# Gate rows of the second token group beside the output projection, the weights' low parts shared by two engines, and a later load of the rotation table

### What is the reference?

```python
def _layer(h, p_l, lst, w, lb, pos, wbuf, prompt):
    u = _rmsnorm(h, w['norm1_g']) @ w['w_in']
    (a_x, a_g, b_q, b_k, b_v, c_q, c_f, c_i, c_g,
     d_q, d_k, d_v, d_o, d_i, d_f) = jnp.split(u, SPLIT_IDX, axis=-1)
    y_a, ... = _rglru(a_x, a_g, ...)                 # causal conv, two gates, a linear recurrence
    q = _rope(_rmsnorm(b_q ...), pos); k = _rope(_rmsnorm(b_k ...), pos)
    y_b = _swa_prompt(q, k, v, sinks)                # attention in a window of 128 (or _swa_sample)
    y_c, s_new = _hgrn2(c_q, c_f, c_i, c_g, lb, s0, ...)   # chunked gated linear attention
    y_d, ... = _mlstm(d_q, d_k, d_v, d_o, d_i, d_f, ...)   # chunked mLSTM with scalar gates d_i, d_f
    h = h + jnp.concatenate([y_a, y_b, y_c, y_d], axis=-1) @ w['w_out']
    f = _rmsnorm(h, w['norm2_g']) @ w['w_up']
    h = h + jnp.square(jax.nn.relu(f)) @ w['w_down']
    return h + jax.nn.sigmoid(h @ w['w_ple_gate']) * (p_l @ w['w_ple_proj']), ...
```

### What was edited?

- GpSimd made all 428 low parts of the weights. Now it makes 38 (those of the output projection, and three at the start of q = 2 and of q = 3), and VectorE makes the other 390 in its own stream; behind the eviction of a dense step it makes those of up to two blocks further on.
- The TensorE part of a mixer step comes behind at least one full dense product (two `down` steps count as one), where it came behind the first dense step of any size.
- A gate of the recurrence was one step with two products; it is now two steps of one product each.
- Group q = 1's gate rows, convolution and their loads stand beside the output projection of q = 0, in other slots.
- The block-diagonal copy of q (`q_diag`) and the 128-row products against it are gone: VectorE multiplies q into the level tiles in place, one operation per level, and TensorE runs a 64-row product per head, as level 6 did.
- `vt` steps alternate between two PSUM banks, `hdiag` comes one step later, and the load of the rotation table is issued in the `post` part of the first `rope` step, so that the square in its `pre` part waits for less.
- A reciprocal in the gate rows becomes one correction step.

```diff
@@ -66,7 +66,7 @@
 DENSE = ('job', 'ahead', 'wout', 'up', 'down', 'ple')
 AUX = ('xin', 'sq', 'pdma', 'resid', 'pload', 'pend', 'ys', 'kvload', 'load', 'lam')
 NO_PE = ('rows', 'conv', 'lru', 'ropeE', 'hprep', 'hE', 'hQ', 'soft', 'supd', 'sout', 'gfin', 'mprep', 'send')
-WEIGHT = dict(rows=0.7, conv=1.0, gate=0.7, lru=1.0, rope=0.7, ropeE=0.7, rot=1.0, vt=0.6, attn=1.6, hprep=1.0, hE=1.2, hQ=0.8,
+WEIGHT = dict(rows=0.7, conv=1.0, gate=0.5, lru=1.0, rope=0.7, ropeE=0.7, rot=1.0, vt=0.6, attn=1.6, hprep=1.0, hE=1.2, hQ=0.8,
...
     if ahead:
-        o = take(q, 'gates', 'ag0', 'ag1') + [('rows', q, 0), ('rows', q, 1)]
+        o = [('rowsT', q)] + take(q, 'ag0', 'ag1')
     else:
         o = take(q, 'gates')
         o += [('norm1', q)] + take(q, 'ax0') if b else take(q, 'ax0') + [('norm1', q)]
         o += [('rows', q, 0)] + take(q, 'ax1', *(() if b or q else ('ag0', 'ag1'))) + [('rows', q, 1)]
-    o += ([] if ahead else [('conv', q, j, n) for j in range(2) for n in range(2)]) + [('rows', q, 2), ('gate', q, 0)]
-    o += (take(q, 'ag0') if q > 1 else []) + [('rows', q, 3), ('gate', q, 1), ('rows', q, 4)]
-    o += (take(q, 'ag1') if q > 1 else []) + [('rows', q, 5), ('lru', q, 0), ('rows', q, 6), ('lru', q, 1), ('rowsT', q)]
+    if ahead:
+        o += [('gate', q, g, j) for g in range(2) for j in range(2)] + [('lru', q, 0), ('lru', q, 1)]
+    else:
+        o += [('conv', q, j, n) for j in range(2) for n in range(2)] + [('rows', q, 2), ('gate', q, 0, 0), ('gate', q, 0, 1)]
+        o += (take(q, 'ag0') if q else []) + [('rows', q, 3), ('gate', q, 1, 0), ('gate', q, 1, 1), ('rows', q, 4)]
+        o += (take(q, 'ag1') if q else []) + [('rows', q, 5), ('lru', q, 0), ('rows', q, 6), ('lru', q, 1), ('rowsT', q)]
...
@@ -95,8 +98,9 @@
     o += take(q, 'ci0', 'ci1', 'cf0', 'cf1') if ahead else []
     o += [('sattn', q, 0), ('soft', q, 0), ('soft', q, 1), ('sattn', q, 1), ('sattn', q, 2)] if b else []
     o += take(q, 'cq0', 'cq1') if ahead else take(q, 'ci0', 'ci1')
-    o += [('vt', q, 1), ('vt', q, 2)] + ([] if ahead else take(q, 'cf0', 'cf1')) + [('hprep', q, 0), ('hprep', q, 1)]
-    o += ([] if ahead else take(q, 'cq0', 'cq1')) + [('hprep', q, 2), ('hdiag', q), ('hprep', q, 3)]
+    o += [('vt', q, 1), ('vt', q, 2)] + ([] if ahead else take(q, 'cf0', 'cf1')) + [('hprep', q, 0)]
+    o += ([] if ahead else take(q, 'cq0')) + [('hprep', q, 1)] + ([] if ahead else take(q, 'cq1'))
+    o += [('hprep', q, 2), ('hprep', q, 3), ('hdiag', q)]
     o += [('hsamp', q, 0), ('supd', q, 0), ('supd', q, 1), ('hsamp', q, 1), ('sout', q, 0), ('sout', q, 1)] if b else []
     o += [('hE', q, 0, g) for g in range(3)] + [('hQ', q, 0)]
...
-AFTER = {('rows', 1): 2, ('conv', 0, 1): 2, ('conv', 1, 1): 2, ('gate', 0): 1, ('gate', 1): 1, ('rows', 5): 2, ('lru', 1): 2,
+AFTER = {('rows', 1): 2, ('hdiag',): 2, ('conv', 1, 1): 2, ('gate', 0, 1): 1, ('gate', 1, 1): 1, ('rows', 5): 2, ('lru', 1): 2,
          ('rowsT',): 2, ('rope', 2): 2, ('ropeE', 1): 1, ('rot', 0): 1, ('rot', 2): 1, ('attn', 0): 2, ('attn', 1): 2,
          ('attn', 2): 1, ('attn', 3): 1, ('attn', 4): 1, ('hE', 0, 0): 1, ('hE', 0, 1): 1, ('hE', 0, 2): 1, ('hQ', 0): 1,
          ('hP', 0, 0): 1, ('hP', 0, 1): 1, ('hP', 0, 2): 1, ('hP', 1, 0): 1, ('hP', 1, 1): 1, ('hP', 1, 2): 1,
          ('hP', 2, 0): 1, ('hP', 2, 1): 1, ('hP', 2, 2): 1, ('hP', 3, 0): 1, ('hP', 3, 1): 1, ('hP', 3, 2): 1,
-         ('mc', 0, 0): 1, ('mc', 0, 1): 1, ('mden', 0): 1, ('mden', 1): 1, ('mden', 2): 1, ('gnorm', 1): 1}
+         ('mc', 0, 0): 1, ('mc', 3, 1): 1, ('mden', 0): 1, ('mden', 1): 1, ('mden', 2): 1, ('gnorm', 1): 1}
+
+
+BESIDE = [[('load', 1, 'gates'), ('load', 1, 'ax0'), ('load', 1, 'ax1')], [('rows', 1, 0), ('conv', 1, 0, 0)],
+          [('rows', 1, 1), ('conv', 1, 0, 1)], [('rows', 1, 2), ('conv', 1, 1, 0)], [('rows', 1, 3), ('conv', 1, 1, 1)],
+          [('rows', 1, 4)], [('rows', 1, 5)], [('rows', 1, 6)]]
 
 
...
@@ -177,10 +186,11 @@
     o += [('ys', 0, k) for k in range(KT)] + early
     assert len(early) == 2
     for q in range(4):
-        ahead = [('load', 1, 'ax0'), ('load', 1, 'ax1')] + [('conv', 1, j, n) for j in range(2) for n in range(2)]
         for n in range(KT):
-            o += [('wout', q, n)] + ([ahead[n]] if q == 0 and n < 6 else [])
-        o += blend(mixer(q + 1), feed(q), 3) if q < 3 else feed(q)
+            o += [('wout', q, n)] + (BESIDE[n] if q == 0 else [])
+        ff = feed(q)
+        first = ff.index(('up', q, 0, 2)) if q == 0 else 0
+        o += ff[:first] + blend(mixer(q + 1), ff[first:], 3) if q < 3 else ff
         o += [('pload', q)]
         for m in range(KT):
             o += [('ple', q, m)] + ([('ys', q + 1, 2 * m), ('ys', q + 1, 2 * m + 1)] if q < 3 and m < 4 else [])
@@ -193,16 +203,20 @@
 
 def _sequence():
 
-    out, held = [], []
+    out, held, passed, late = [], [], 0.0, False
     for x in ORDER:
+        if late and x[0] not in ('sq', 'resid'):
+            out, held, late = out + held, [], False
         if x[0] in AUX:
             if x[0] == 'ys':
                 out, held = out + held, []
             out.append((x, 'aux'))
         elif x[0] in DENSE:
-            out, held = out + [(x, 'dense')] + held, []
+            out.append((x, 'dense'))
+            passed += 0.5 if x[0] == 'down' else 1.0
+            late = passed >= 1.0
         else:
-            out, held = out + held + [(x, 'pre')], []
+            out, held, passed = out + held + [(x, 'pre')], [], 0.0
             if x[0] not in NO_PE:
                 held = [(x, 'pe'), (x, 'post')]
...
@@ -278,6 +287,23 @@
 
 
 W_ROW = _weight_rows()
+
+
+def _low_parts():
+
+    by_pool = {JOBS[x][0] for x in JOBS if x[0] == 'wout'}
+    for q in (2, 3):
+        first = JOBS[('job', q, 'gates')][0]
+        by_pool |= set(range(first + 2, first + 5))
+    rank, n = [], [0, 0]
+    for j in range(len(W_ROW)):
+        e = int(j in by_pool)
+        n[e] += 1
+        rank.append((e, n[e]))
+    return rank
+
+
+LOW = _low_parts()
 
 
...
-        rows8, row_z, row_t1, row_t2, row_ln, row_f, row_b = (slot(a) for a in (8, 6, 7, 2, 3, 4, 5))
+        rows8 = slot(8)
+
+        def rows_of(q):
+
+            if q == 1:
+                return slot(13), slot(14), slot(15), slot(16), nrm1, slot(15)
+            return tuple(slot(a) for a in (6, 7, 2, 3, 4, 5))
+
         early = flat(6, 2)[:, 0:8 * CH].rearrange("p (n t) -> p n t", n=8)
-        q_diag = flat(15, 2)[:, 0:8 * CH].rearrange("p (l j h t) -> p l j h t", l=4, j=2, h=2)
...
         @block.tensor
         def _(pe):
+            def low_ready(j):
+                pe.wait_ge(lo_made[LOW[j][0]], LOW[j][1])
+
...
-                q, g = x[1:]
-                for j in range(2):
-                    pe.wait_ge(conv_v, 2 * q + j + 1)
-                    mix(MIX[('gate', q, g, j)], q, pc(q // 2, 'wr' if g == 0 else 'wi', j * P, P), slot(11 + j))
+                q, g, j = x[1:]
+                pe.wait_ge(conv_v, 2 * q + j + 1)
+                mix(MIX[x], q, pc(q // 2, 'wr' if g == 0 else 'wi', j * P, P), slot(11 + j))
...
-                if v not in (0,):
+                if v in (1, 3):
                     pe.wait_ge(vt_c, 5 * q + v)
+                elif v == 4:
+                    pe.wait_ge(hc_sv, NC * (q + 1))
                 for c in range(NC):
-                    last = pe.transpose(pm[:, 4, c * P:(c + 1) * P], slot(SLOT[VT[v]])[:, c * CH:(c + 1) * CH], ident)
+                    last = pe.transpose(pm[:, 3 if v in (2, 4) else 4, c * P:(c + 1) * P], slot(SLOT[VT[v]])[:, c * CH:(c + 1) * CH], ident)
                 last.then_inc(vt_t, 1)
...
                         pe.wait_ge(hc_oc, g)
                         pe.wait_ge(hc_sv, g)
                     pe.wait_ge(hc_kk, 3 * g + 2)
-                    pe.wait_ge(hc_kq, 3 * g + 2)
+                    pe.wait_ge(hc_kq, 2 * g + 2)
                 if s == 1:
                     pe.wait_ge(hc_kk, 3 * g + 3)
-                    pe.wait_ge(hc_kq, 3 * g + 3)
                     pe.wait_ge(hc_lv, 8 * g + 5)
                 if s < 2:
                     for l in (range(4), range(4, 7))[s]:
                         bank, at = LEV_AT[l]
-                        el, half = level(l), 1 << l
+                        el, odd = level(l), halves(level(l), l)[1]
                         for j in range(2):
-                            if l < 6:
-                                out = pm[:, bank + j, :].rearrange("p (h s) -> p h s", h=2)[:, :, at:at + 64]
-                                last = pe.matmul(out, el[:, j, :], q_diag[:, l % 4, j], start=True, stop=True)
-                                continue
                             for hh in range(2):
                                 r = slice(64 * hh, 64 * hh + 64)
-                                last = pe.matmul(pm[:, bank + hh, j * 256 + at:j * 256 + at + 64], el[r, j, :],
-                                                 el[r, j, half:], start=True, stop=True)
```

(131 more changed lines are left out.)

### What does the profiler show before the change?

The page is one execution under the profiler, slowest core; times in us unless marked ns, Lnnn a source line. Parts: engine busy times, 40 slices in busy tenths (PEclk is TensorE's granted clock), DMA queues, the critical chain, the costliest instruction groups (busy, mean ns, idle before and its releaser), DMA issues.

```text
span 2966.9 us, 43775 instructions
## 1 busy us (share of the span) xinstructions
PE 2818.4 (95%) x17944; PEld 2495.7 (84%) x17944; DVE 1347.5 (45%) x2398; ACT 1114.2 (38%) x1728; POOL 1440.4 (49%) x896
## 2 busy tenths in 40 slices
PE   7998998899989999999999899999999999999998
PEld 6878776677867898989998887878789779999998
DVE  6647346556645545435442266544453423222222
ACT  5442334542333444433332344533333243322222
POOL 3336333445734744446642554434664265555453
PEclk9999999999999999999998999999999899999999
DMA  4322222332232432222222242323222234233232
GB/s 163 111 86 65 86 73 78 109 104 82 79 102 80 136 106 79 85 78 85 81 80 63 72 150 79 107 66 100 85 85 81 65 91 153 93 93 93 92 94 86
DMA packets 85717, 274.20 MB, mean 92 GB/s; under 512 B 9994, under 2 KB 10762, under 8 KB 85520
## 3 DMA queue, kind: packets, MB, share of 16 engines
q1 hardware_dynamic: 71312, 243.23, 26.3%
q10 hardware_dynamic: 14208, 28.18, 2.7%
HBM read 251.31 MB, written 20.06 MB: 91 GB/s over the span
## 4 chain that ended last, share of the span: by engine, by line
PE 78%; DVE 6%; POOL 4%; ACT 3%; issue 2%; DMA 1%; ACTq 0%; SPq 0%; DVEq 0%; POOLq 0%
PE pj L644 23%; PE pj L646 23%; PE pj L645 23%; POOL w_lo L1559 2%; DVE sl L1656 2%; PE pm L728 1%; PE pm L912 1%; POOL m_lo L1629 1%; ACT w_hi L1072 1%; PE pm L993 1%; DMA out_y<-res 1%; PE pm L1012 1%; PE pm L820 1%; DVE wide L2091 0%; PE pm L832 0%
## 5 line engine op out<-in xcount | busy, mean ns | idle before, releaser
L1559 POOL TENSOR_TENSOR w_lo<-w_raw,w_hi 128x1024 fp32r<-128x1024 f32 x428 | 1051.3, 2460 | 1038.5 <-ACT w_hi L1072 1038.0
L644 PE MATMUL pj<-m_hi,w_hi 128*128 128x260 f32 (+1 forms) x2320 | 748.0, 322 | 18.1 <-POOL w_lo L1559 7.5
L646 PE MATMUL pj<-m_hi,w_lo 128*128 128x260 f32 (+1 forms) x2320 | 732.6, 316 | 0.0
L645 PE MATMUL pj<-m_lo,w_hi 128*128 128x260 f32 (+1 forms) x2320 | 732.3, 316 | 0.0
L644 PE MATMUL pj<-hid,w_hi 128*128 128x260 f32 (+1 forms) x1920 | 631.0, 329 | 21.0 <-POOL hid L1622 9.9
L646 PE MATMUL pj<-hid,w_lo 128*128 128x260 f32 (+1 forms) x1920 | 622.3, 324 | 0.0
L1072 ACT ACTIVATE w_hi<-w_raw 128x1024 fp32r<-128x1024 f32 x428 | 447.7, 1051 | 394.9 <-PE pj L646 373.7
L645 PE MATMUL pj<-hid,w_hi 128*128 128x260 f32 (+1 forms) x1536 | 496.6, 323 | 0.0
L644 PEld LDWEIGHTS pj<-m_hi,w_hi 128*128 128x128 f32 x2320 | 442.4, 191 | 55.5 <-POOL w_lo L1559 12.9
L645 PEld LDWEIGHTS pj<-m_lo,w_hi 128*128 128x128 f32 x2320 | 441.7, 190 | 31.5 <-issue 3.4
L646 PEld LDWEIGHTS pj<-m_hi,w_lo 128*128 128x128 f32 x2320 | 441.7, 190 | 28.8
(11 more groups left out here) (318 smaller groups left out, 3254.4 us busy)
## 6 DMA issues: line engine op xcount, KB each, us to landing
w_raw<-in_w SPq DMA_DIRECT2D x428, 512.0 KB, 3.5
out_e<-stage SPq DMA_DIRECT2D x23, 260.0 KB, 3.8
sl<-out_e SPq DMA_DIRECT2D x23, 260.0 KB, 4.0
out_y<-res ACTq DMA_DIRECT2D x16, 260.0 KB, 4.6
out_y<-res ACTq DMA_DIRECT2D x16, 256.0 KB, 4.6
x_b<-in_x SPq DMA_DIRECT2D x4, 520.0 KB, 13.7
res<-in_x ACTq DMA_DIRECT2D x8, 260.0 KB, 4.7
res<-out_y ACTq DMA_DIRECT2D x8, 260.0 KB, 5.4
```

Of the source, the lines that this page charges most:

```text
L644: pe.matmul(out, wh, hi[:, k, c0:c1], start=(k == 0), stop=False)
L645: pe.matmul(out, wh, lo[:, k, c0:c1], start=False, stop=False)
L646: last = pe.matmul(out, wl, hi[:, k, c0:c1], start=False, stop=(k == n - 1))
L1559: pool.tensor_tensor(w_lo[:, j % RAW_BUFS, :], w_raw[:, j % RAW_BUFS, :], w_hi[:, j % HI_BUFS, :].bitcast(F32), ALU.subtract).then_inc(lo_ ...
```

### How long did it take before?

| | before |
|---|---|
| median of three executions | 2978.51 us |
| profiled execution, its own time | 2969.13 us |
| its span in the trace | 2966.9 us |
| TensorE busy | 2818.4 us (95%) |
| VectorE busy | 1347.5 us (45%) |
| ScalarE busy | 1114.2 us (38%) |
| GpSimd busy | 1440.4 us (49%) |
| GpSimd, `w_lo` (line 1559), 428 of 128x1024 | 1051.3 us, mean 2460 ns |
| ScalarE, `w_hi` (line 1072), 428 of 128x1024 | 447.7 us, mean 1051 ns |
| mean granted TensorE clock | 0.975 |

### Faster or slower?

The edit hardly moved the run time (-0.29%).

With more executions of both kernels the kernel before has a median of 2973.01 us (twelve executions) and the changed one of 2964.75 us (twelve). The ratio is 0.9971, with a 95% interval of 0.996 to 0.9983: the change gains about 8.3 us, a fifth of what was forecast. The profiled execution has a span of 2962.9 us, against 2966.9 before.

The account below looks back on a forecast made before the run. The prediction took TensorE to set the time: 2978 us minus 65 of waits, plus 15 for the 64-row products, plus some 7 of new VectorE waits, gave 2935 us, range 2882 to 2992 us.

Parts of the forecast that it names:

- TensorE sets the time and its idle time is what can be won: Whole kernel: TensorE is busy 2818.4 of 2966.9 us, so about 148 us of idle time can be won back.
- 65 us of waits: TensorE's waits on the helper engines: 60 to 70 us won back, entered in the sum as minus 65 us.
- 56.7 us that were named: The part of the won-back waits listed by row, given as 57 us: gates, low part, hidden low part, GpSimd's product.
- The low part of the feed-forward's hidden activations: TensorE's 9.9 us wait for GpSimd's hidden low part should mostly go, as GpSimd loses 390 operations.
- GpSimd's product ahead of the diagonal: TensorE's 9.1 us wait for this product should mostly go, as GpSimd loses some 960 of its 1440 us.
- The 19.4 us ascribed to the gates: Gates' product waits 19.4 us in five places for ScalarE; split steps with a dense product between should remove most.
- The wait for the weights' low part: TensorE's 18.3 us wait for GpSimd's low part should mostly go, as GpSimd loses 390 operations of 2.46 us.
- 7 us of new waits on VectorE: VectorE now waits in order for each high part of ScalarE; some 7 us added to the sum.
- The strongest way to a slower kernel: Mixers of first 1000 us: VectorE evicts late, 390 delays of 0.2 us, time 3010 us; slower overall 0.22.
- The 64-row products cost TensorE 15 us: Level products: 88 ns each against 132 ns for 128-column ones, but twice as many, so about 15 us more.
- VectorE reaches about 1890 us and still does not set the time: VectorE takes 390 subtractions at 1505 ns, 590 us, less some 45 us; about 1890 us or 64%, under TensorE.
- The wider spacing thins the small waits: Mixers: wider spacing thins TensorE's many small waits, within the 60 to 70 us won back; no separate size.

### Why was the prediction right in its direction and wrong in its size?

The main cause of the measured outcome is the rotation table's load in its new place. The caches of the samples are now issued ahead of it on ScalarE's queue, and one of them, 127 partitions in one transfer at 26 GB/s, holds the table's issue for 9.0 us in both odd groups, where it took 0.57 us before. ScalarE stands still, TensorE behind it, and TensorE's clock is at 0.50 after the gap. With the caches issued one step later the kernel took 2943.97 us, and with that transfer cut in two 2942.92 us: the fault costs 21 us, and without it the change would have gained 29 us on the kernel before (2973.38) and not 8.

- *TensorE sets the time and its idle time is what can be won.* Right. Idle time fell from 148.5 to 135.3 us, and to 118.8 us with the caches issued later (2942.3 - 2823.5).
- *The table's move got no term in the sum.* This is the step that failed most, and it is worth 21 us: the prediction sums waits and busy times, and the move changes neither by itself. What it changes is the order of transfers on one queue.
- *65 us of waits go.* This term was too large as well, even without the fault: idle time fell by 29.7 us with the caches issued later. Of the 56.7 us that were named 39.7 are left. The low part of the feed-forward's hidden activations went from 9.9 to 2.4 us, as forecast, and GpSimd's product ahead of the diagonal only from 9.1 to 4.8 us. The 19.4 us ascribed to the gates were the waits of a helper that serves a later norm too; the gates' own wait went from 15.8 to 2.2 us. The wait for the weights' low part, 18.3 us, was counted as gone and came to 24.6 us: in most of the span it fell from 16.7 to 13.8 us, and beside the output projection of q = 0 it rose from 1.6 to 10.8 us.
- *7 us of new waits on VectorE.* Too small. Added over all lines, TensorE's waits for GpSimd fell from 46.7 to 21.9 us, and those for VectorE rose from 55.7 to 68.0 us, by 12.3 us. The weights' low part alone brings 17.4 us; against it the level products' wait for VectorE's copy out of PSUM, which the prediction did not count, fell from 13.8 to 4.2 us.
- *The strongest way to a slower kernel: VectorE, held behind ScalarE, evicts late.* This did not come about. With all low parts back on GpSimd the kernel took 2977.1 us, so the sharing is worth 12 us.
- *The 64-row products cost TensorE 15 us.* Wrong in sign. The price of 88 ns came from 128 instructions of level 6; with all levels in this form an instruction takes 61.0/896 = 68 ns, and the levels together 61.0 us against 63.8 before.
- *VectorE reaches about 1890 us and still does not set the time.* Right in the second half. It reached 1560.9 us, as the low part took 1271 ns and not 1505, and as its operations with two inputs in SBUF became faster beside a mostly idle GpSimd (1266 to 757 ns at 512 columns). With all low parts on GpSimd VectorE was busy for 1280.1 us, so 494.8 us of low parts added only 280.8 us. The prediction called its price an upper figure, but did not price the gain of the other operations.
- *The wider spacing thins the small waits.* Right: with TensorE's part put back behind the first dense step of any size the kernel took 2973.55 us, so the spacing is worth 9 us. The hidden low part's wait was then 12.5 us; it was 2.4 us with the wider spacing even where GpSimd made all low parts, so the spacing removed it and not the free GpSimd.

Sharing and spacing together bring 21 us if they add, which no run tried, and the table's load takes 21 us back. By that sum the 8 us that are left belong to the other parts (the split gates, the gate rows beside the output projection, the two PSUM banks of `vt`, the levels), which were not measured one by one. The direction of the prediction held because the gains together exceed the cost of a step that it did not price.

What stays open is the longer wait for the weights' low part beside the output projection of q = 0. The timeline around 450 to 470 us, where one wait of 4.1 us and one of 4.3 us stand, shows VectorE in the gate rows' scans and the convolution from 450.2 to 455.1 us, ahead of the residual's eviction, and ScalarE waiting 6.2 us for that residual ahead of the next high part. That this order makes the wait is read from the trace and not shown, as no run undid the placement. Nor did a run undo the change of the levels alone.

### What carries over to other kernels?

When a DMA issue is moved, list what then stands ahead of it on the same queue: here a transfer that moved only 26 GB/s held the next issue for 9 us and with it all later work of the engine that issues, which no busy time shows. Spread such a transfer (112 and 15 partitions in place of 127), or issue what is needed first ahead of it. Price an operation by the state of the other engines after the change, not before it. And where a wait is read from a helper's line, find out which steps it belongs to before counting it as won.

### What did the runs show of the hardware?

- A DMA issue that takes 0.57 us by itself took 8.99 and 9.03 us behind a load of 508 KB that ran at 26 GB/s, and 0.57 us behind the same bytes in two transfers.
- A VectorE operation of 128x512 with both inputs in SBUF took 1266 ns with GpSimd busy for 1440 us of the span, 757 ns with GpSimd at 517 us, and 1332 ns with the low parts back on GpSimd. The Trainium skill, in "SBUF — State Buffer", section "Who interferes with whom", says that a VectorE instruction with two SBUF inputs contends with a GpSimd instruction that reads SBUF. These runs agree. Operations with an input in PSUM, as the residual's 128x512, took 685 ns before and after.
- Two gaps of under 10 us cost more than themselves: TensorE stood idle for 8.5 and 6.3 us in them, and then its granted clock was 0.50 from 529 to 534 us and 0.54 from 1894 to 1900 us. With the caches issued later, and both gaps gone, the profiled span was 20.6 us shorter, 4.1 us of them TensorE's busy time.
